# Two output projections whose tokens are multiplied as 512 and 32 instead of as 272 and 272

## The chip, the core and the metric

The kernel runs on one core of a Trainium2 chip. The core has a matrix engine (TensorE; PE in the profile, with PEld for its loads of weights), a vector engine (DVE), a scalar engine (ACT), GpSimd (POOL) and a queue engine (SP). Each engine runs its own list of instructions in order, and semaphores tie the lists together. The metric is the device time of one execution in microseconds, the median of several runs. Before the change it is 3966.67 us (three runs, 3966.28 to 3976.24).

## The reference

One inference step of a two-layer encoder on 512 tokens of a prompt and 32 tokens of a running sample, 544 tokens in all, each of 1024 numbers in float32. Layer 0 is a feed-forward block, a pair of attention mixers (A: top-k sparse, B: forgetting attention) and a feed-forward block; layer 1 is a feed-forward block, a gated DeltaNet mixer and a feed-forward block. The two mixers end in one matrix product each, the output projections of the title:

```python
    o = jnp.concatenate([o_a.reshape(B, T, D_A), o_b.reshape(B, T, D_B)], axis=-1)
    y = o @ w['ab_w_out']                 # (T, 1024) @ (1024, 1024), layer 0
...
    y = o.reshape(B, T, H_C * DV_C).astype(h.dtype) @ w['gdn_w_out']   # layer 1
...
def add_branch(x, y, g, gate, weight):
    return x + weight * gate[:, None, :] * rms_norm(y, g)
```

Prompt and sample are computed apart in the reference. In the kernel they lie side by side as columns 0 to 511 (`0:TP`) and 512 to 543 (`TP:T`) of one activation array, since a projection treats all tokens alike.

## The kernel before, in words

Activations are held as [128 partitions, 8 blocks of features, 544 tokens]; the features lie on the partitions. A matrix product of 1024 by 1024 is done in eight **units**, one for each block of 128 output features. A unit walks over k, the eight blocks of input features. To get near float32 accuracy from the matrix engine's faster float32r format, weights and activations are both split into a high and a low part (`w_hi`, `w_lo`; `h_hi`, `h_lo`), and each k takes three products: w_hi by h_hi, w_hi by h_lo, w_lo by h_hi. The weights (128 by 128) are the stationary operand and are loaded again for every matmul; the tokens are the moving operand. A matmul writes at most 512 columns (one bank of PSUM), so the 544 tokens are multiplied in two pieces. Before, these are two halves of 272 (`HT`), in two neighbouring banks. So one k of one unit is six matmuls of 272 columns, called a **k-step** below, and a unit is 48 matmuls.

`unit` (line 567) is one unit. `first_pair` (line 581) does the first two units of a product interleaved, with the second four k behind the first, so that the matmuls can begin while the later activations are still being made. `product` (line 664) is a first pair and then a hardware loop over pairs of units. The output projections are `product(FIRST["ab_out"], ...)` and `product(FIRST["gdn_out"], ...)`, four pairs each. The feed-forward blocks and the two input projections use the same `unit` and `first_pair`.

The order around a projection is set by queues and semaphores alone:

- SP loads the weights of a pair of units (1 MB) into `raw`; POOL splits each unit's weights into `w_hi[:, u]` (line 491) and `w_lo[:, u]` (line 494). There are two such buffers, one for each parity u of the unit, so POOL may split unit n only when the matmuls of unit n-2 are over (`unit_done`).
- PE waits for the split and for the unit's two banks to be free (`bank_free[u]`); there are two pairs of banks.
- DVE copies the finished 544 columns out of PSUM into `y` in one instruction (line 1632, in `y_copied`), frees the banks, and adds up the squares for the norm (lines 1590 and 1593) that ACT has made from `y` (line 1068).
- After the eighth unit: the last copy, ACT's last square, DVE's last sum, two matmuls that sum over the partitions (`y_sum`, line 609), the reciprocal root on ACT, the residual add on DVE and POOL, and then the next norm and the next feed-forward block. PE has nothing else to do meanwhile.

Of the kernel before, what the change touches and what calls it, by code (L numbers as in the profile page):

```python
# [23 lines left out]
TP, TS = 512, 32  # L24
T = TP + TS
HT = T // 2
# [12 lines left out]
NH = 8  # L39
TOPK_P, TOPK_S = 128, 136  # L40
GROUPS = ((0, TP), (TP, T))

DVE_TILES = KD - len(POOL_TILES)
FFN_PAIRS = KB * (KD + KD // 2)
# [2 lines left out]
OUT_PAIRS = KD // 2  # L47
# [15 lines left out]
def first_pairs():  # L63

    at, out = 0, {}
    for name, n in (("ffn0", FFN_PAIRS), ("ab_in", AB_PAIRS), ("ab_out", OUT_PAIRS), ("ffn1", FFN_PAIRS),
                    ("ffn2", FFN_PAIRS), ("gdn_in", GDN_PAIRS), ("gdn_out", OUT_PAIRS), ("ffn3", FFN_PAIRS)):
        out[name] = at
        at += n
    assert at == PAIRS and PAIRS % 2 == 0  # L70
    return out


FIRST = first_pairs()
# [43 lines left out]
def build(nc, io):  # L118
    with ExitStack() as ctx:
        def sb(name, shape, dt=F32):  # L120
            return ctx.enter_context(nc.sbuf_tensor(name, shape, dt))

        def sem(name):
            return ctx.enter_context(nc.semaphore(name))
# [7 lines left out]
        h_hi = sb("h_hi", [P, KD, T], F32R)  # L132
        h_lo = sb("h_lo", [P, KD, T], F32R)
# [31 lines left out]
        y = cut("k t", k=KD, t=T)  # L165
# [82 lines left out]
        psum = ctx.enter_context(nc.psum_tensor("psum", [P, 8, 512], F32))  # L248

        def halves(bank):  # L250

            return psum[:, bank:bank + 2, 0:HT]

        def split(ap):
            return ap.rearrange("p (b t) -> p b t", b=2)
# [8 lines left out]
        bank_free = [sem("bank_free0"), sem("bank_free1")]  # L264
# [53 lines left out]
        o_ready = sem("o_ready")  # L318
# [60 lines left out]
        g_ready = sem("g_ready")  # L379
# [7 lines left out]
        items = []  # L387
# [148 lines left out]
        def _(pe):  # L536
# [27 lines left out]
                if part == 3:  # L564
                    mm.then_inc(ada_turned, 1)

            def unit(u, n, hi, lo, ready=None, tail_ready=None):

                pe.wait_ge(w_split, 2 * n + u + 1)
                pe.wait_ge(bank_free[u], n + 1)  # L570
                for k in range(KD):
                    if ready:
                        ready(k)
                    for b in range(2):
                        w = slice(k * P, (k + 1) * P)
                        t = slice(b * HT, (b + 1) * HT)
                        for i, (a, m) in enumerate(((w_hi, hi), (w_hi, lo), (w_lo, hi))):
                            mm = pe.matmul(psum[:, 2 * u + b, 0:HT], a[:, u, w], m[:, k, t],  # L578
                                           start=(k == 0 and i == 0), stop=(k == KD - 1 and i == 2))
                mm.then_inc(unit_done, 1)  # L580

            def first_pair(n, hi, lo, ready):


                for u in range(2):
                    pe.wait_ge(bank_free[u], n + 1)
                pe.wait_ge(w_split, 2 * n + 2)
                lag = KD // 2
                for step in range(KD + lag):
                    for u in range(2):  # L590
                        k = step - lag * u
                        if not 0 <= k < KD:
                            continue
                        if u == 0:
                            ready(k)
                        for b in range(2):
                            w = slice(k * P, (k + 1) * P)
                            t = slice(b * HT, (b + 1) * HT)
                            for i, (a, m) in enumerate(((w_hi, hi), (w_hi, lo), (w_lo, hi))):
                                mm = pe.matmul(psum[:, 2 * u + b, 0:HT], a[:, u, w], m[:, k, t],  # L600
                                               start=(k == 0 and i == 0), stop=(k == KD - 1 and i == 2))
                        if k == KD - 1:
                            mm.then_inc(unit_done, 1)

            def y_sum(n):

                pe.wait_ge(sq_summed, KD * (n + 1))
                for b in range(2):
                    mm = pe.matmul(psum[:, 4 + b, 0:HT], ones[:], tmp[:, 0, b * HT:(b + 1) * HT], start=True, stop=True)
                mm.then_inc(y_sq_total, 1)  # L610
# [9 lines left out]
            def ffn(f, n0, n_pre):  # L620
                def gate_up(n):
                    unit(0, n, h_hi, h_lo)
                    unit(1, n, h_hi, h_lo)
# [37 lines left out]
            y_sum(1)  # L661
            norm_sum(2)

            def product(first, pairs, hi, lo, ready=None):
                if ready:
                    first_pair(first, hi, lo, ready)
                with pe.Fori(first + bool(ready), first + pairs) as n:
                    unit(0, n, hi, lo)
                    unit(1, n, hi, lo)

            def rel_bias():

# [135 lines left out]
            def attention(mixer):  # L808
                e0 = first_item[mixer]
                for s in range(e0, e0 + n_items + 3):  # L810
                    if s < e0 + n_items:
                        logits(s)
                    if e0 <= s - 2 < e0 + n_items:
                        turn_probs(s - 2)
                    if e0 <= s - 3:
                        values(s - 3)
# [19 lines left out]
            pe.wait_ge(p_turn_ready, n_items)  # L836
            turn_values("B", n0)
            attention("B")
            product(FIRST["ab_out"], OUT_PAIRS, h_hi, h_lo, lambda k: pe.wait_ge(o_ready, len(items) // 2))
            y_sum(3)  # L840
            norm_sum(4)
            ffn(1, FIRST["ffn1"], 2)
# [164 lines left out]
            def gated_norm_sums():  # L1007
                pe.wait_ge(state_new, len(steps))
                for h in range(NH):
                    pe.wait_ge(g_sq_ready, h + 1)  # L1010
                    if h >= 2:
                        pe.wait_ge(g_ln_done, h - 1)
                    for b in range(2):
                        mm = pe.matmul(psum[:, 4 + 2 * (h % 2) + b, 0:HT], ones[:], g_sq[:, h % 2, b * HT:(b + 1) * HT],
                                       start=True, stop=True)
                    mm.then_inc(g_sq_summed, 1)
# [28 lines left out]
                if n >= 2:  # L1045
                    recur_os(n - 2)
            gated_norm_sums()
            product(FIRST["gdn_out"], OUT_PAIRS, h_hi, h_lo, lambda k: pe.wait_ge(g_ready, k + 1))
            y_sum(9)
            norm_sum(10)  # L1050
            ffn(3, FIRST["ffn3"], 5)
# [5 lines left out]
        def _(act):  # L1057
# [16 lines left out]
            def gated(n, k):  # L1074

                act.wait_ge(sq_ready, KD * n + k + 1)
                for g, (a, b) in enumerate(GROUPS):
                    op = act.activation(y[:, k, a:b], y[:, k, a:b], ACT.Copy, scale=gate_out[:, n // 2, k, g:g + 1])
# [27 lines left out]
            def modulate(n, sub):  # L1106

                for k in range(KD):
# [4 lines left out]
                    for to in (h32[:, k % 2], h_hi[:, k])[:2 - k % 2]:  # L1113
                        for g, (a, b) in enumerate(GROUPS):
                            op = act.activation(to[:, a:b], tmp[:, k % 2, a:b], ACT.Identity,
# [111 lines left out]
            def exps(e):  # L1227
                _, i, _ = items[e]
                n = keys_of(i)
                act.wait_ge(max_ready, e + 1)  # L1230
                if e >= 2:
                    act.wait_ge(p_turn_done, e - 1)
                act.activation(probs[:, e % 2, 0:n], neg_logits[:, e % 2, 0:n], ACT.Exp, scale=-1.0,
                               bias=neg_max[:, e % 2:e % 2 + 1], accum_out=p_sum[:, e % 2:e % 2 + 1])\
                    .then_inc(exp_done, 1)
# [267 lines left out]
        def _(dve):  # L1503
# [82 lines left out]
            def y_squares(n, k):  # L1586

                dve.wait_ge(sq_ready, KD * n + k + 1)
                if k == 0:
                    dve.tensor_copy(tmp[:, 0], sq[:, 0]).then_inc(sq_summed, 1)  # L1590
                else:
                    dve.wait_ge(sq_summed, KD * n + k)
                    dve.tensor_tensor(tmp[:, 0], tmp[:, 0], sq[:, k % 2], ALU.add).then_inc(sq_summed, 1)
# [34 lines left out]
            def y_copied(first, n_norm):  # L1628

                for m in range(KD):  # L1630
                    dve.wait_ge(unit_done, 2 * first + m + 1)
                    dve.tensor_copy(split(y[:, m]), halves(2 * (m % 2))).then_inc(bank_free[m % 2], 1)
                    if m:
                        y_squares(n_norm, m - 1)
                y_squares(n_norm, KD - 1)
# [89 lines left out]
            def normal(e):  # L1725
                _, i, _ = items[e]
                n = keys_of(i)
                dve.wait_ge(exp_done, e + 1)
                then(dve.reciprocal(p_inv[:, e % 2:e % 2 + 1], p_sum[:, e % 2:e % 2 + 1]))
                dve.tensor_scalar(probs[:, e % 2, 0:n], probs[:, e % 2, 0:n], p_inv[:, e % 2:e % 2 + 1], None,  # L1730
                                  ALU.mult).then_inc(p_ready, 1)
# [484 lines left out]
```

## Time and profile before

| | before |
|---|---|
| median of three runs | 3966.67 us (3966.28 to 3976.24) |
| span of the profiled execution | 3966.7 us |
| PE matmul busy | 3697.3 us (93%), 26506 matmuls |
| PE weight loads busy | 3441.6 us (87%), 26506 loads |
| POOL busy | 2197.0 us (55%) |
| DVE busy | 1991.0 us (50%) |
| output projection of layer 0 | 1228.72 to 1279.9 us of the span |
| output projection of layer 1 | 3270.93 to 3320.9 us of the span |

The profile is one execution. The busy time of a matmul is modelled up to the end of its pipeline, so busy times of neighbours overlap, and the price of one in a stream is the distance between two starts, not its duration. The granted clock (PEclk) is 1.00 at 2.4 GHz and 0.50 at 1.2 GHz.

### The profile page before, as it was taken

The page shows a single profiled execution, that of the slowest core. Times are in us where ns is not written, and L with a number is a line of the kernel's source. Part 1 is how long each engine was busy: PE and PEld are TensorE (multiplying, and loading weights), DVE is VectorE, ACT ScalarE, POOL GpSimd, SP SyncE. Part 2 cuts the span into 40 slices and gives each one's busy share as a digit, 9 for nine tenths or more (in the row PEclk, how much of TensorE's full clock was granted, in tenths as well). Part 3 has the DMA queues.
Part 4 walks back from the last instruction along what each step waited for, and adds up shares of the span by engine and source line. Part 5 has one row for each costly group of instructions (what it writes and reads, how often), then busy time and mean ns, then how long its engine had stood idle before and what let it go on. Part 6 is the DMA issues. An engine that isn't in the chain of part 4 may idle for free.

```text
span 3966.7 us, 63424 instructions
## 1 busy us (share of the span) xinstructions
PE 3697.3 (93%) x26506; PEld 3441.6 (87%) x26506; DVE 1991.0 (50%) x2200; ACT 580.2 (15%) x1157; POOL 2197.0 (55%) x956
## 2 busy tenths in 40 slices
PE   6999999899999899999899999989889997999997
PEld 3999999778567899999789999978878777999997
DVE  5734636549533737356553443566765335322334
ACT  2000000321332200000210000042132123000001
POOL 3767767556003567667666777756600005777775
PEclk9999999899789999999899999989999658999998
DMA  5333323243001324223122232212300001222221
GB/s 204 136 108 111 136 101 118 78 107 131 7 22 43 106 97 144 106 106 140 64 95 101 105 113 100 101 56 75 79 9 1 1 1 54 85 87 93 85 85 65
DMA packets 80752, 342.75 MB, mean 86 GB/s; under 512 B 13960, under 2 KB 17544, under 8 KB 50936
## 3 DMA queue, kind: packets, MB, share of 16 engines
q1 hardware_dynamic: 36976, 248.02, 17.6%
q10 hardware_dynamic: 43656, 93.04, 7.3%
q8 instruction: 86, 1.41, 0.1%
q14 instruction: 34, 0.28, 0.0%
HBM read 329.93 MB, written 11.11 MB: 86 GB/s over the span
## 4 chain that ended last, share of the span: by engine, by line
PE 74%; issue 12%; POOL 6%; DVE 5%; ACT 2%; ACTq 1%; POOLq 0%; DVEq 0%
PE psum L578 61%; POOL w_lo L494 3%; POOL w_hi L491 2%; PE psum L562 2%; DVE arena L1532 1%; PE psum L1001 1%; PE psum L983 1%; PE psum L943 1%; PE psum L955 1%; PE psum L1004 1%; PE psum L1002 1%; PE psum L958 1%; ACTq L1141 1%; PE psum L545 1%; PE psum L616 1%
## 5 line engine op out<-in xcount | busy, mean ns | idle before, releaser
L491 POOL TENSOR_TENSOR w_hi<-raw,one_col 128x1024 fp32r<-128x1024 f32 x464 | 934.7, 2014 | 1682.9 <-PE psum L600 829.4
L578 PE MATMUL psum<-h_hi,w_hi 128*128 128x272 f32 x5120 | 1489.5, 291 | 21.9 <-POOL w_lo L494 16.1
L578 PE MATMUL psum<-h_hi,w_lo 128*128 128x272 f32 x5120 | 1481.5, 289 | 0.0
L578 PE MATMUL psum<-h_lo,w_hi 128*128 128x272 f32 x5120 | 1477.8, 289 | 0.0
L494 POOL TENSOR_TENSOR w_lo<-raw,w_hi 128x1024 fp32r<-128x1024 f32 x464 | 1221.2, 2632 | 36.4
L578 PEld LDWEIGHTS psum<-h_hi,w_hi 128*128 128x128 f32 x5120 | 965.2, 189 | 43.1 <-issue 42.0
L578 PEld LDWEIGHTS psum<-h_lo,w_hi 128*128 128x128 f32 x5120 | 965.4, 189 | 0.2 <-issue 0.2
L578 PEld LDWEIGHTS psum<-h_hi,w_lo 128*128 128x128 f32 x5120 | 964.5, 188 | 0.0
L578 PE MATMUL psum<-hid_hi,w_hi 128*128 128x272 f32 x2048 | 607.4, 297 | 0.6
L578 PE MATMUL psum<-hid_hi,w_lo 128*128 128x272 f32 x2048 | 600.1, 293 | 0.0
L578 PE MATMUL psum<-hid_lo,w_hi 128*128 128x272 f32 x2048 | 598.0, 292 | 0.0
L1603 DVE TENSOR_TENSOR arena<-arena,psum 128x544 f32<-128x544 f32 x128 | 92.3, 721 | 655.8 <-PE psum L578 635.9
L1615 DVE TENSOR_TENSOR arena<-arena,psum 128x544 f32<-128x544 f32 x128 | 92.1, 720 | 643.9 <-PE psum L578 643.9
L578 PEld LDWEIGHTS psum<-hid_hi,w_hi 128*128 128x128 f32 x2048 | 394.5, 193 | 3.4 <-issue 1.9
L578 PEld LDWEIGHTS psum<-hid_lo,w_hi 128*128 128x128 f32 x2048 | 394.5, 193 | 0.0
L578 PEld LDWEIGHTS psum<-hid_hi,w_lo 128*128 128x128 f32 x2048 | 393.4, 192 | 0.0
L1135 ACT ACTIVATE arena<-psum 128x544 f32<-128x544 f32 x128 | 80.0, 625 | 2096.2 <-PE psum L578 2092.0
L1532 DVE SCALAR_TENSOR_TENSOR arena<-arena,c_t 128x1536 f32<-128x1536 f32 (+1 forms) x182 | 368.3, 2064 | 0.0
L1608 DVE TENSOR_TENSOR hid_lo<-arena,hid_hi 128x544 fp32r<-128x544 f32 x128 | 358.4, 2800 | 4.4
L1606 DVE CAST hid_hi<-arena 128x544 fp32r<-128x544 f32 x128 | 193.3, 1510 | 4.4
L600 PE MATMUL psum<-h_hi,w_hi 128*128 128x272 f32 x256 | 84.1, 329 | 40.7 <-DVE h_lo L1583 39.2
L562 PEld LDWEIGHTS psum<-ones,arena 128*128 128x128 f32 x528 | 72.3, 214 | 38.5 <-DVE arena L1532 37.6
(284 smaller groups left out, 3328.3 us busy)
## 6 DMA issues: line engine op xcount, KB each, us to landing
raw<-in_w_stream SPq DMA_DIRECT2D x232, 1024.0 KB, 4.8
arena<-in_ada_w ACTq DMA_DIRECT2D x72, 768.0 KB, 5.6
arena<-in_ada_w ACTq DMA_DIRECT2D x32, 384.0 KB, 4.3
spare<-in_ada_w ACTq DMA_DIRECT2D x5, 768.0 KB, 16.9
rel_spread<-arena ACTq DMA_DIRECT2D x1, 3072.0 KB
spare_h<-in_ada_w ACTq DMA_DIRECT2D x3, 768.0 KB, 15.7
x<-in_x_t SPq DMA_DIRECT2D x1, 2176.0 KB, 18.6
out_y_t<-x SPq DMA_DIRECT2D x1, 2176.0 KB, 7.0
```

Of the source, the lines that this page charges most:

```text
L491: pool.tensor_tensor(w_hi[:, u], raw[:, s, u], one_col[:].broadcast_to([P, D]), ALU.mult)\
L494: pool.tensor_tensor(w_lo[:, u], raw[:, s, u], w_hi[:, u].bitcast(F32), ALU.subtract)\
L545: mm = pe.matmul(psum[0:2, b, :], c_t[:, k, :], ada_second[k][:, b * 512:(b + 1) * 512], start=(k == 0), stop=(k == KD - 1))
L562: mm = pe.matmul(psum[:, 7, 2 * t + g:2 * t + g + 1], ada_sum[:, g, t * P:(t + 1) * P], ones[:, 0:1], start=True, stop=True)
L578: mm = pe.matmul(psum[:, 2 * u + b, 0:HT], a[:, u, w], m[:, k, t], start=(k == 0 and i == 0), stop=(k == KD - 1 and i == 2))
L600: mm = pe.matmul(psum[:, 2 * u + b, 0:HT], a[:, u, w], m[:, k, t], start=(k == 0 and i == 0), stop=(k == KD - 1 and i == 2))
L1135: act.activation(split(silu[:, j % 2]), halves(0), ACT.Silu).then_inc(bank_free[0], 1)
L1532: op = dve.scalar_tensor_tensor(ada_sum[:, g, 0:n], ada_w[:, k, 0:n], c_t[:, k, g:g + 1], ada_sum[:, g, 0:n], ALU.mult, ALU.add)
L1603: dve.tensor_tensor(split(h32[:, j % 2]), split(silu[:, j % 2]), halves(2), ALU.mult)\
L1606: dve.tensor_copy(hid_hi[:, j], h32[:, j % 2]).then_inc(hid_rounded, 1)
L1608: dve.tensor_tensor(hid_lo[:, j], h32[:, j % 2], hid_hi[:, j].bitcast(F32), ALU.subtract)\
L1615: dve.tensor_tensor(split(y[:, m]), split(y[:, m]), halves(2 * (m % 2)), ALU.add)\
```

## The change

A constant `HALVES = ((0, HT), (HT, T))` is added beside the existing `GROUPS = ((0, TP), (TP, T))`. `unit`, `first_pair` and `product` take the cut as a parameter, with the halves as the default; both output projections pass `GROUPS`. So there a k-step is three matmuls of 512 columns and then three of 32, with the same weights as before. DVE's copy out of PSUM becomes two, since the two pieces no longer have one length. All other products keep the halves.

```diff
-                    for b in range(2):
+                    for b, (t0, t1) in enumerate(parts):
                         w = slice(k * P, (k + 1) * P)
-                        t = slice(b * HT, (b + 1) * HT)
+                        t = slice(t0, t1)
                         for i, (a, m) in enumerate(((w_hi, hi), (w_hi, lo), (w_lo, hi))):
-                            mm = pe.matmul(psum[:, 2 * u + b, 0:HT], a[:, u, w], m[:, k, t],
+                            mm = pe.matmul(psum[:, 2 * u + b, 0:t1 - t0], a[:, u, w], m[:, k, t],
...
-            product(FIRST["ab_out"], OUT_PAIRS, h_hi, h_lo, lambda k: pe.wait_ge(o_ready, len(items) // 2))
+            product(FIRST["ab_out"], OUT_PAIRS, h_hi, h_lo, lambda k: pe.wait_ge(o_ready, len(items) // 2), GROUPS)
...
-            product(FIRST["gdn_out"], OUT_PAIRS, h_hi, h_lo, lambda k: pe.wait_ge(g_ready, k + 1))
+            product(FIRST["gdn_out"], OUT_PAIRS, h_hi, h_lo, lambda k: pe.wait_ge(g_ready, k + 1), GROUPS)
...
                     dve.wait_ge(unit_done, 2 * first + m + 1)
-                    dve.tensor_copy(split(y[:, m]), halves(2 * (m % 2))).then_inc(bank_free[m % 2], 1)
+                    dve.tensor_copy(y[:, m, 0:TP], psum[:, 2 * (m % 2), 0:TP])
+                    dve.tensor_copy(y[:, m, TP:T], psum[:, 2 * (m % 2) + 1, 0:TS]).then_inc(bank_free[m % 2], 1)
```

On PE, at the start of the first pair of the projection of layer 0 (line 600), behind the last matmuls of attention, the list reads before:

```order
L803 MATMUL psum<-arena,spare 64x32 x40
L600 MATMUL psum<-h_hi,w_hi 128x272
L600 MATMUL psum<-h_lo,w_hi 128x272
L600 MATMUL psum<-h_hi,w_lo 128x272
L600 MATMUL psum<-h_hi,w_hi 128x272
L600 MATMUL psum<-h_lo,w_hi 128x272
L600 MATMUL psum<-h_hi,w_lo 128x272
```

and after (line numbers one higher):

```order
L804 MATMUL psum<-arena,spare 64x32 x40
L601 MATMUL psum<-h_hi,w_hi 128x512
L601 MATMUL psum<-h_lo,w_hi 128x512
L601 MATMUL psum<-h_hi,w_lo 128x512
L601 MATMUL psum<-h_hi,w_hi 128x32
L601 MATMUL psum<-h_lo,w_hi 128x32
L601 MATMUL psum<-h_hi,w_lo 128x32
```

Nothing is moved: number and order of the matmuls stay, and in each k-step 240 columns go from each matmul of the second three to one of the first three. On DVE, in the middle of the same projection (copies of finished units and sums of squares), the list reads before:

```order
L1632 COPY arena<-psum 128x544 [waits unit_done]
L1593 TENSOR_TENSOR arena<-arena 128x544 [waits sq_summed,sq_ready]
L1632 COPY arena<-psum 128x544 [waits unit_done]
L1593 TENSOR_TENSOR arena<-arena 128x544 [waits sq_summed,sq_ready]
L1632 COPY arena<-psum 128x544 [waits unit_done]
```

and after:

```order
L1633 COPY arena<-psum 128x512 [waits unit_done]
L1634 COPY arena<-psum 128x32
L1594 TENSOR_TENSOR arena<-arena 128x544 [waits sq_summed,sq_ready]
L1633 COPY arena<-psum 128x512 [waits unit_done]
L1634 COPY arena<-psum 128x32
```

Here each unit has one DVE instruction more, of 32 columns, and the banks are freed behind it.

## Rows read from the trace of the kernel before

**Rows 1.** The page's busy time (us, share of the span, instructions), and its chain by engine.

```profile
PE 3697.3 (93%) x26506; PEld 3441.6 (87%) x26506; DVE 1991.0 (50%) x2200; ACT 580.2 (15%) x1157; POOL 2197.0 (55%) x956
...
PE 74%; issue 12%; POOL 6%; DVE 5%; ACT 2%; ACTq 1%; POOLq 0%; DVEq 0%
```

**Rows 2.** Windows: from:to, length; busy us (xcount) of PE, PEld, DVE, ACT, POOL; PEclk, DMA, GB/s.

```profile
1228.72:1279.90 51.18, 50.38 (x384) 50.10 (x384) 16.36 (x13) 9.56 (x19) 31.81 (x14) 0.96 0.17 62
3270.93:3320.90 49.97, 49.03 (x386) 48.55 (x384) 20.76 (x24) 11.35 (x22) 32.02 (x14) 1.00 0.25 85
...
1244.00:1278.00 34.00, 34.00 (x271) 34.00 (x271) 14.35 (x11) 8.38 (x18) 26.01 (x12) 1.00 0.25 93
1228.70:1232.40 3.70, 3.68 (x16) 3.70 (x17) 0.00 (x0) 0.00 (x0) 0.00 (x0) 0.50 0.02 4
```

**Rows 3.** Timeline, DVE, projection of layer 0: start, length, instruction, idle before and its releaser.

```profile
1227.95 0.29 DVE L1743 CAST h_hi<-psum 128x128 fp32r<-128x128 f32 x1 [9.72 <-PE psum L803]
...
1249.83 0.72 DVE L1632 COPY arena<-psum 128x544 f32<-128x544 f32 x1 [4.33 <-PE psum L578]
...
1280.09 0.73 DVE L1632 COPY arena<-psum 128x544 f32<-128x544 f32 x1 [3.47 <-PE psum L578]
```

**Rows 4.** Timeline, POOL, one unit of that projection.

```profile
1274.15 1.90 POOL L491 TENSOR_TENSOR w_hi<-raw,one_col 128x1024 fp32r<-128x1024 f32 x1 [1.33 <-PE psum L578]
1276.12 2.75 POOL L494 TENSOR_TENSOR w_lo<-raw,w_hi 128x1024 fp32r<-128x1024 f32 x1
```

**Rows 5.** Timeline, PE, start of that projection at a granted clock of 0.50.

```profile
1229.08 0.43 PE L600 MATMUL psum<-h_lo,w_hi 128*128 128x272 f32 x1
1229.31 0.43 PE L600 MATMUL psum<-h_hi,w_lo 128*128 128x272 f32 x1
```

**Rows 6.** Timeline, PE, a stream of float32 matmuls of 512 columns.

```profile
53.65 7.89 PE L545 MATMUL psum<-spare_h,c_t 128*2 128x512 f32 x18
```

**Rows 7.** Source L545: durations in ns (min/median/max) of the 512-column matmuls.

```profile
L545 PE MATMUL psum<-spare_h,c_t x18: 592/592/592, 53.6 to 60.9; 128*2 128x512 f32 x18
```

**Rows 8.** Timeline, PE, matmuls of one column with 128x128 weights, granted 1.00, then 0.50.

```profile
220.62 1.40 PE L562 MATMUL psum<-ones,arena 128*128 128x1 f32 x12
...
189.89 2.72 PE L562 MATMUL psum<-ones,arena 128*128 128x1 f32 x12 [4.08 <-DVE arena L1532]
192.47 0.57 PE L578 MATMUL psum<-hid_hi,w_hi 128*128 128x272 f32 x1
```

**Rows 9.** Timeline, PEld, the loads where the float32r products follow (granted 1.00, then 0.50).

```profile
221.85 0.19 PEld L578 LDWEIGHTS psum<-hid_hi,w_hi 128*128 128x128 f32 x1
221.96 0.19 PEld L578 LDWEIGHTS psum<-hid_lo,w_hi 128*128 128x128 f32 x1
...
192.40 0.33 PEld L578 LDWEIGHTS psum<-hid_hi,w_hi 128*128 128x128 f32 x1
192.62 0.33 PEld L578 LDWEIGHTS psum<-hid_lo,w_hi 128*128 128x128 f32 x1
```

**Rows 10.** Source: loads of L600 (float32r) and L795 (float32), matmuls of L562.

```profile
L600 PEld LDWEIGHTS psum<-h_hi,w_hi x256: 186/188/330, 74.4 to 3367.8; 128*128 128x128 f32 x128
...
L562 PE MATMUL psum<-ones,arena x528: 167/250/374, 61.5 to 2586.5; 128*128 128x1 f32 x176
...
L795 PEld LDWEIGHTS psum<-arena,spare x320: 132/137/231, 994.1 to 1217.2; 128*64 128x64 f32 x160
```

**Rows 11.** Timeline and source: short matmuls with 64 columns of weights, and with 32.

```profile
1219.16 8.76 PE L803 MATMUL psum<-arena,spare 128*64 128x32 f32 x80 [0.88 <-ACT arena L1246]
...
1207.17 0.22 PE L753 MATMUL psum<-arena 64*32 64x32 f32 x2
...
L753 PE MATMUL psum<-arena x32: 189/190/193, 1086.6 to 1212.5; 64*32 64x32 f32 x32
```

**Rows 12.** Windows in attention and in the DeltaNet recurrence.

```profile
1195.00:1207.00 12.00, 12.00 (x73) 7.23 (x72) 4.77 (x16) 3.89 (x9) 0.00 (x0) 1.00 0.00 0
3072.00:3225.00 153.00, 148.67 (x652) 114.34 (x652) 50.37 (x166) 25.52 (x104) 0.00 (x0) 0.61 0.00 1
```

More of the change, by code:

```diff
@@ L41 @@
 GROUPS = ((0, TP), (TP, T))
+HALVES = ((0, HT), (HT, T))
 DVE_TILES = KD - len(POOL_TILES)
@@ L565, in ada_total, with unit @@
                     mm.then_inc(ada_turned, 1)
-            def unit(u, n, hi, lo, ready=None, tail_ready=None):
+            def unit(u, n, hi, lo, ready=None, parts=HALVES):
                 pe.wait_ge(w_split, 2 * n + u + 1)
@@ L573, in unit, with first_pair @@
                         ready(k)
-                    for b in range(2):
+                    for b, (t0, t1) in enumerate(parts):
                         w = slice(k * P, (k + 1) * P)
-                        t = slice(b * HT, (b + 1) * HT)
+                        t = slice(t0, t1)
                         for i, (a, m) in enumerate(((w_hi, hi), (w_hi, lo), (w_lo, hi))):
-                            mm = pe.matmul(psum[:, 2 * u + b, 0:HT], a[:, u, w], m[:, k, t],
+                            mm = pe.matmul(psum[:, 2 * u + b, 0:t1 - t0], a[:, u, w], m[:, k, t],
                                            start=(k == 0 and i == 0), stop=(k == KD - 1 and i == 2))
                 mm.then_inc(unit_done, 1)
-            def first_pair(n, hi, lo, ready):
+            def first_pair(n, hi, lo, ready, parts=HALVES):
                 for u in range(2):
@@ L595, in first_pair @@
                             ready(k)
-                        for b in range(2):
+                        for b, (t0, t1) in enumerate(parts):
                             w = slice(k * P, (k + 1) * P)
-                            t = slice(b * HT, (b + 1) * HT)
+                            t = slice(t0, t1)
                             for i, (a, m) in enumerate(((w_hi, hi), (w_hi, lo), (w_lo, hi))):
-                                mm = pe.matmul(psum[:, 2 * u + b, 0:HT], a[:, u, w], m[:, k, t],
+                                mm = pe.matmul(psum[:, 2 * u + b, 0:t1 - t0], a[:, u, w], m[:, k, t],
                                                start=(k == 0 and i == 0), stop=(k == KD - 1 and i == 2))
@@ L662, in _, with product @@
             norm_sum(2)
-            def product(first, pairs, hi, lo, ready=None):
+            def product(first, pairs, hi, lo, ready=None, parts=HALVES):
                 if ready:
-                    first_pair(first, hi, lo, ready)
+                    first_pair(first, hi, lo, ready, parts)
                 with pe.Fori(first + bool(ready), first + pairs) as n:
-                    unit(0, n, hi, lo)
-                    unit(1, n, hi, lo)
+                    unit(0, n, hi, lo, parts=parts)
+                    unit(1, n, hi, lo, parts=parts)
             def rel_bias():
```

## The prediction

> **What bounds the kernel now.** I read the page's busy times first. PE stands at 93% and its weight loads at 87%, and the chain of waits gives 74% of the span to PE against 6% to POOL and 5% to DVE [rows 1]. So what PE does in a projection is on the path unless something else ends last there. The windows of the two projections settle that: PE and PEld are busy for 50.38 and 50.10 of 51.18 us and for 49.03 and 48.55 of 49.97 us, 384 matmuls of the projection each (two records more in the second belong to the norm sums ahead of it), while POOL has 31.8 us of work and DVE 16 to 21 [rows 2]. DVE waits 3.47 us for PE in front of each unit's copy [rows 3], and POOL needs 1.90 + 2.75 us for a unit's weights and then waits 1.33 us for PE [rows 4]. Both are held by PE, so a PE that is faster or slower here moves the end one for one. With 93% busy one might think that only columns count, but PEld is as full as PE: each matmul brings its own weights, and a load is covered only while a matmul before it streams long enough. That is the question of this change.
>
> **The pace now.** Between two copies of DVE, five units apart, lie 1280.09 - 1249.83 = 30.26 us [rows 3]: 6.05 us a unit of 48 matmuls, or 126 ns from one start to the next, at a granted clock of 1.00 (2.4 GHz). The window in the middle gives the same, 34.00 us for 271 records, 125.5 ns [rows 2]. At 0.50 (1.2 GHz) the distance is 227 ns [rows 5], which is 272 columns at 1.2 GHz with nothing added. So one column costs 0.833 ns there and 0.417 ns at the full clock, and 126 ns is 113.3 ns of columns and 12.8 ns of something else. A k-step is 6 x 126.1 = 757 ns at the full clock.
>
> **The columns that move cost nothing.** The three long matmuls take 240 columns more each, 100 ns: 226 ns a start. The three short ones have 240 columns less. If only columns and the fixed 12.8 ns counted, they would take 26 ns each, and the k-step would stay at 3 x 226 + 3 x 26 = 757 ns.
>
> **The floor under a short matmul.** It can't start before its weights are in. What a stream of nearly empty matmuls with 128x128 weights costs is in the trace: twelve of one column. At the half clock the matmul behind them starts (192.47 - 189.89) / 12 = 215 ns later per matmul [rows 8]. At the full clock they end 1.40 us after the first one's start [rows 8]; with the first ended after 0.17 us (the shortest duration of the line, rows 10), eleven intervals of (1.40 - 0.17) / 11 = 112 ns are left. Those weights are float32. That float32r weights cost the same is seen where the projections' kind of matmul follows: two loads of w_hi start at 221.85 and 221.96, 0.11 us apart, and at 192.40 and 192.62, 0.22 us apart at the half clock [rows 9]. The durations agree: 64 columns of float32 take 137 ns, and the 56 more that 64 further ones cost (half of 112) make 193; 128 float32r columns take 188 [rows 10]. I take 112 ns at the full clock and 215 at the half one.
>
> So a k-step becomes 3 x 226 + 3 x 112 = 1,014 ns, 257 ns more (86 ns for each short matmul); at the half clock 3 x 427 + 3 x 215 = 1,926 ns against 1,360.
>
> **The sum.** A projection has 8 units x 8 k = 64 k-steps. Layer 1 runs at 1.00 throughout [rows 2]: 64 x 0.257 = +16.5 us. Layer 0 begins with 3.6 us at 0.50, sixteen matmuls [rows 2], 2.7 k-steps; after the change the same time at 0.50 holds 1.9. Before: 3.6 + 61.3 x 0.757 = 50.0 us; after: 3.6 + 62.1 x 1.014 = 66.6 us; +16.6 us. The idle time of about 1 us where PE enters the loop stays in both.
>
> **DVE's second copy.** Out of PSUM, 128 columns take 0.29 us and 544 take 0.72 [rows 3], that is 0.155 us and 1.03 ns a column. Two copies of 512 and 32 are 0.68 + 0.19 = 0.88 us, 0.15 more (bounds: nothing, and a whole further copy of 0.72). Seven of the eight are hidden: DVE waits 3.47 us for PE before each, and will wait more. The eighth stands on the path, since nothing runs on PE while the norm is made: 2 x 0.15 = +0.3 us, at most 1.4. POOL's split of a unit, 4.7 us, is covered by a unit of 8.1 us as it was by 6.05; its wait for PE grows from 1.33 to some 3.4 us. SP's loads of weights come at the pace of the splits. No wait and no queue entry is added elsewhere. The input of the second projection is made by DVE one k after another; PE asks for each later than before, so nothing new waits.
>
> Sum: 16.5 + 16.6 + 0.3 = 33.4 us on a span of 3966.7 us, which is also the median of the runs: **4000 us**.
>
> **What is unsure in it.** (a) The 12.8 ns beside the columns could belong to a load that shares the array with a matmul of its own length, and vanish for a long one. Float32 matmuls of 512 columns stand (7.89 - 0.592) / 17 = 429 ns apart [rows 6, 7], 2.4 over their columns (two clocks a column). With 216 for a long one the sum falls by 10 x 384 = 3.8 us. (b) It could grow with the columns: 126 / 272 x 512 = 237 ns, +4.2 us. (c) The 126 ns might itself be the distance of two float32r loads: a short matmul would then cost 126, +5.4 us. (d) Everything behind a projection comes later, and so meets the changes of the clock elsewhere. The stretch of 3.6 us at 0.50 that one projection has and the other has not is worth 1.8 us; two such, either way: 3.6. The forecast's own range is thus 3993 to 4013.
>
> **Rivals.**
>
> *Float32r weights load at half the price.* For it: float32r columns stream in half the time of float32 ones (0.417 against 429 / 512 = 0.84 ns), and weights might too; short matmuls with 64-column loads stand no more than 8.76 / 80 = 110 ns apart at the half clock, where 128-column loads stand at 215 [rows 8, 11], so at the full clock half the columns would give near 56 ns. Against it: the starts and durations of the float32r loads. The k-step would be 3 x 226 + 3 x 56 = 846 ns, +11.4 us in all: 3978. Chance 0.06.
>
> *Loads run ahead, and the change isn't slower.* The long matmuls leave room for three loads; if PE fetched them early, the short matmuls would follow each other at some 28 ns, as two with 32-column weights do (0.22 - 0.19 us) [rows 11]. With 216 ns for a long one a k-step is 732 ns: -25 ns x 128 = -3.2 us, 3964, within what can't be told from no change. It decides from 36 ns on: below that a short matmul makes the projection no slower. Against it: the twelve one-column matmuls had the same chance to have loads ahead after a stream of float32r products, and they took a full load each [rows 8]. Chance 0.05. The Trainium skill, TensorE: Matmul & The Clock Gate, section "Wait — 56ns, not 53.3ns?", says that start-to-start never falls below about 25 ns however small the matmul, and gives 25 ns for 32 columns; by that the change would cost nothing. It is a figure without a load in front of each matmul as far as the trace bears it out.
>
> *A long matmul costs less than its columns.* If neighbouring matmuls overlapped, so that a long one stood no further off than a 272 does now, the k-step would be 3 x 126 + 3 x 112 = 714 ns: -43 ns x 128 = -5.5 us, 3961. Against it: 227 ns for 272 columns at 1.2 GHz and 429 ns for 512 float32 columns, both the full price. Chance 0.02. The same page, section "Back-to-back issue gap", has sustained spacings of about 131 ns at 512 columns and 81 at 128; by those the k-step would be 636 ns and the time near 3951. The trace disagrees: 126 ns at 272 columns is already above what lies between the two.
>
> *The granted clock falls in the projections.* A stretch can be almost wholly busy on PE and still be granted little: in the recurrence 148.67 of 153 us are busy at 0.61; against that, attention holds 1.00 with loads for only 7.23 of 12 us [rows 12]. Half of the new matmuls are short. At 0.50 throughout both projections, 126 k-steps would cost 0.91 us more each: +115 us, 4115. Chance 0.04.
>
> **How the numbers follow.** Forecast 0.83. A measurement here can tell about 0.3%, 12 us. Slower by more: the forecast, the clock and a part of the first rival, which ends on the line: 0.88. Within: the rest of it, and the two that gain 3 to 6 us: 0.10. Faster: 0.02. The range goes down to the first rival, and up a little beyond the forecast's own: 3977 to 4014.
>
> **What would show it.** In the profile after, the two windows should last about 68 and 66.5 us; DVE's copies in mid-projection should start 8.1 us apart; three starts 226 ns apart should be followed by three 112 ns apart, also where a record's start runs ahead of its work; weight loads should be back to back behind the short ones. The 32-column copy should take about 0.2 us. Copies 6.8 us apart mean the first rival, 6.0 or less the next two, a PEclk of 0.5 the last. If the windows grow as said but the time doesn't, then something else held the path, which I exclude.

## The result, and the profile after

| | before | after |
|---|---|---|
| median | 3966.48 us (3966.23 to 3976.24, 4 runs) | 4000.78 us (4000.34 to 4001.17, 4 runs) |
| ratio, 95% interval | | 1.0083 (1.0068 to 1.0097) |
| span of the profiled execution | 3966.7 us | 3999.1 us |
| PE busy, weight loads busy | 3697.3, 3441.6 us | 3731.2, 3459.6 us |

The kernel is slower by 34.3 us; 33.4 were forecast. The two profiled executions differ by 32.4 us. First the windows of the two projections in the profile after (from:to, length; busy us and count of PE, PEld, DVE, ACT, POOL; granted clock, DMA share, GB/s), the answer to [rows 2]:

```profile
1227.40:1296.10 68.70, 67.76 (x384) 58.97 (x384) 16.85 (x23) 9.65 (x20) 32.60 (x15) 0.97 0.13 46
3286.70:3353.80 67.10, 66.25 (x386) 57.73 (x384) 22.83 (x33) 11.38 (x23) 32.50 (x15) 1.00 0.19 63
```

They were 51.18 and 49.97 us long; the new ones reach about 1 us further behind the last matmul, so they are some 16.5 us longer for the same work. The count of matmuls, the POOL work and the granted clock are nearly what they were. DVE's copies of finished units in the projection of layer 0 (start, length, instruction, idle before), the answer to [rows 3]:

```profile
1254.00 0.69 DVE L1633 COPY arena<-psum 128x512 f32<-128x512 f32 x1 [5.94 <-PE psum L579]
1254.61 0.18 DVE L1634 COPY arena<-psum 128x32 f32<-128x32 f32 x1
...
1295.20 0.69 DVE L1633 COPY arena<-psum 128x512 f32<-128x512 f32 x1 [5.66 <-PE psum L579]
```

Five units take 41.20 us, 8.24 each against 6.05: a k-step of 1,030 ns against 757. DVE waits 5.66 us for PE, not 3.47. One k-step on PE in the middle of the same projection, and the first matmul of the next:

```profile
1267.20 0.48 PE L579 MATMUL psum<-h_hi,w_hi 128*128 128x512 f32 x1
1267.52 0.40 PE L579 MATMUL psum<-h_lo,w_hi 128*128 128x512 f32 x1
1267.75 0.40 PE L579 MATMUL psum<-h_hi,w_lo 128*128 128x512 f32 x1
1267.99 0.18 PE L579 MATMUL psum<-h_hi,w_hi 128*128 128x32 f32 x1
1268.02 0.26 PE L579 MATMUL psum<-h_lo,w_hi 128*128 128x32 f32 x1
1268.13 0.26 PE L579 MATMUL psum<-h_hi,w_lo 128*128 128x32 f32 x1
1268.24 0.48 PE L579 MATMUL psum<-h_hi,w_hi 128*128 128x512 f32 x1
```

Here a record's start has to be read with care. The first two short matmuls seem 0.03 us apart, and the first long one takes 0.32 us until the next. A matmul record can begin while the matmul still waits for its weights, and the wait then lies inside it. The loads show it (PEld, same stretch):

```profile
1267.76 0.19 PEld L579 LDWEIGHTS psum<-h_hi,w_hi 128*128 128x128 f32 x1
1268.00 0.19 PEld L579 LDWEIGHTS psum<-h_lo,w_hi 128*128 128x128 f32 x1
1268.11 0.19 PEld L579 LDWEIGHTS psum<-h_hi,w_lo 128*128 128x128 f32 x1
1268.22 0.19 PEld L579 LDWEIGHTS psum<-h_hi,w_hi 128*128 128x128 f32 x1
1268.33 0.19 PEld L579 LDWEIGHTS psum<-h_lo,w_hi 128*128 128x128 f32 x1
1268.57 0.19 PEld L579 LDWEIGHTS psum<-h_hi,w_lo 128*128 128x128 f32 x1
```

Four loads stand 0.11 us apart, three intervals; the others wait for a long matmul, some 0.23 us. The step is three long streams and three loads with nothing under which they could hide. So the three starts 226 ns apart and three 112 ns apart that were forecast are seen in the loads and in the sum, and not in the starts of the matmul records.

By stages, from the first start of one to that of the next: the projection of layer 0, from its first to its 384th matmul start, took 51.05 us and takes 67.51 (+16.5); that of layer 1 took 49.60 and takes 65.95 (+16.3). What stands before the first is 1.3 us shorter, what stands between the two and behind them 0.9 us longer. +32.4 us in all, the difference of the spans.

### The profile page after: what moved, and what is told of

It reads as the page before. It is cut to its first block, busy times and chain, and to the rows that moved or that the text cites. A ratio compares the mean times of both kernels' runs of the same rounds, so it can differ in the third digit from the quotient of the medians.

```text
span 3999.1 us, 63440 instructions
## 1 busy us (share of the span) xinstructions
PE 3731.2 (93%) x26506; PEld 3459.6 (87%) x26506; DVE 1990.6 (50%) x2216; ACT 580.2 (15%) x1157; POOL 2197.0 (55%) x956
## 4 chain that ended last, share of the span: by engine, by line
PE 56%; issue 5%; DVE 4%; POOL 3%; ACT 1%; ACTq 0%; POOLq 0%; DVEq 0%
PE psum L579 44%; POOL w_hi L492 1%; POOL w_lo L495 1%; PE psum L1002 1%; PE psum L984 1%; PE psum L944 1%; PE psum L956 1%; PE psum L1005 1%; PE psum L601 1%; PE psum L563 1%; PE psum L1003 1%; PE psum L959 1%; DVE arena L1533 1%; DVE arena L1855 0%; PE psum L905 0%
## 5 line engine op out<-in xcount | busy, mean ns | idle before, releaser
L579 PE MATMUL psum<-h_hi,w_hi 128*128 128x272 f32 (+1 forms) x5120 | 1496.3, 292 | 20.2 <-POOL w_lo L495 14.4
L579 PE MATMUL psum<-h_hi,w_lo 128*128 128x272 f32 (+1 forms) x5120 | 1486.2, 291 | 0.0
L579 PE MATMUL psum<-h_lo,w_hi 128*128 128x272 f32 (+1 forms) x5120 | 1486.1, 290 | 0.0
L601 PE MATMUL psum<-h_hi,w_hi 128*128 128x272 f32 (+2 forms) x256 | 86.1, 336 | 41.0 <-DVE h_lo L1584 39.4
```

The lines of the kernel that those rows point to most:

```text
L579: mm = pe.matmul(psum[:, 2 * u + b, 0:t1 - t0], a[:, u, w], m[:, k, t], start=(k == 0 and i == 0), stop=(k == KD - 1 and i == 2))
L601: mm = pe.matmul(psum[:, 2 * u + b, 0:t1 - t0], a[:, u, w], m[:, k, t], start=(k == 0 and i == 0), stop=(k == KD - 1 and i == 2))
```

## The experiments

The kernel before was measured again beside each group of runs. Its medians there were 3970.39, 3968.80 and 3968.66 us, with single runs from 3964.4 to 3979.9, against 3966.48 above. So a difference of some 4 us between times of two groups means nothing. The ratios are each to the kernel before of the same group.

### One projection alone

```diff
-            product(FIRST["gdn_out"], ..., lambda k: pe.wait_ge(g_ready, k + 1), GROUPS)
+            product(FIRST["gdn_out"], ..., lambda k: pe.wait_ge(g_ready, k + 1))
```

with the one copy on DVE for this projection.

> Only the projection of layer 0 is cut 512/32; that of layer 1 keeps the halves and one copy on DVE. If each projection carries its own cost to the end (theory: 192 short matmuls each, waiting for their weights), half of the 34.3 us stays: 3983.3 us, between 3981 and 3986. Rival: the cost sits in one of the two or in what comes behind them (clock, norm): 3967 or 4000. The layer-1 window should be back at 49.6 us from the first to the last start.

Measured: 3985.64 us (3982.93 to 3988.51), ratio to before 1.0037 (1.0023 to 1.0051), against 1.0083 for both. Its windows, layer 0 and layer 1:

```profile
1228.70:1297.40 68.70, 67.78 (x384) 59.01 (x384) 16.79 (x23) 9.60 (x20) 32.56 (x15) 0.97 0.13 46
3288.10:3338.80 50.70, 49.05 (x386) 48.57 (x384) 21.47 (x25) 11.38 (x23) 32.67 (x15) 1.00 0.24 84
```

The time lies between the 3981 and 3986 that were expected, and the projection of layer 1 is back at 49.60 us from the first to the last start. The cost is that of two equal parts, each inside its projection.

### Half the weights for a short matmul

```diff
-                        w = slice(k * P, (k + 1) * P)
+                        rows = P // 2 if t1 - t0 == TS else P
+                        w = slice(k * P, k * P + rows)
...
-                            mm = pe.matmul(psum[:, 2 * u + b, 0:t1 - t0], ...
+                            mm = pe.matmul(psum[0:rows, 2 * u + b, 0:t1 - t0], ...
```

> As the changed kernel, but the matmuls of 32 columns use only 64 of their 128 weight columns (the other half of the sample's output features is left out). Their number, their moving columns and everything else stay. Theory (a start waits for the load of its weights, 112 ns for 128 columns, 56 for 64): two of the three intervals behind short matmuls are set by a half load, the third by the full load of the next long one: 56, 56, 112, so 2 x 56 x 128 = 14.3 us less than 4000.8: 3986.5 us. Rival (a floor of the matmul itself, whatever its weights): nothing, 4000.8 us. If all three were halved: 3979.5 us.

Measured: 3988.13 us (3987.61 to 3989.07), 12.7 us less than the changed kernel (14.3 were expected); in the profiles the two projections are 13.3 us shorter together. The loads around one set of short matmuls:

```profile
1262.44 0.13 PEld L580 LDWEIGHTS psum<-h_hi,w_hi 128*64 128x64 f32 x1
1262.67 0.13 PEld L580 LDWEIGHTS psum<-h_lo,w_hi 128*64 128x64 f32 x1
1262.72 0.14 PEld L580 LDWEIGHTS psum<-h_hi,w_lo 128*64 128x64 f32 x1
1262.78 0.19 PEld L580 LDWEIGHTS psum<-h_hi,w_hi 128*128 128x128 f32 x1
1262.89 0.19 PEld L580 LDWEIGHTS psum<-h_lo,w_hi 128*128 128x128 f32 x1
```

0.05 or 0.06, twice, and then 0.11 us: two half loads and the full one of the next long matmul. The distance of DVE's copies gives 923 ns a k-step (7.386 us a unit), 107 less, 53 for each half load. The moving columns and the number of matmuls are unchanged, so it is not a floor that every matmul has. These matmuls also write 64 partitions of PSUM and not 128; that the price is the load's and not that of the writing shows in the starts of the loads above, and in the cuts further down, where up to 200 written columns cost no more than 32.

### Long and short in turns

```diff
-                    for b, (t0, t1) in enumerate(parts):
...
-                        for i, (a, m) in enumerate(((w_hi, hi), (w_hi, lo), (w_lo, hi))):
+                    for b, i in order_of(parts):
```

`order_of` puts the two pieces inside each of the three products in the two output projections, and leaves the order elsewhere.

> As the changed kernel, but in a k-step long and short matmuls alternate (512, 32, 512, 32, 512, 32). Theory (one load ahead and no more): the load for a short one is hidden under the long one, the load for the next long one is exposed behind each short one: three floors of 112 ns as before, 4000.8 us. Rival (several loads can be ahead, and the three shorts in a row only exhausted them): a short one costs 28 ns, 3 x 84 x 128 = 32 us less: 3968.5 us.

Measured: 4055.96 us (4055.19 to 4056.29), ratio 1.0216 (1.0199 to 1.0233): neither of the expected times. The windows tell the two projections apart (two stretches of layer 0, then layer 1):

```profile
1227.00:1231.00 4.00, 3.98 (x13) 3.42 (x14) 0.00 (x0) 0.00 (x0) 0.00 (x0) 0.50 0.02 4
1231.00:1350.20 119.20, 119.05 (x373) 100.78 (x372) 16.05 (x21) 9.55 (x19) 31.73 (x15) 0.50 0.07 27
3340.80:3407.00 66.20, 66.20 (x385) 57.62 (x384) 22.02 (x30) 11.38 (x22) 31.83 (x14) 1.00 0.19 64
```

In layer 1, at 1.00, the projection takes 66.18 us from the first to the last start, as in the changed kernel (65.95). So the load of a short matmul is hidden, the one behind it is not, and loads don't run further ahead: that question is answered as the theory said. In layer 0 the granted clock was 0.50 when the projection began, and it stayed there for all 122.8 us; in the changed kernel it rose 3.6 us after the start. A k-step there takes 1.92 us (two copies of DVE 15.36 us apart), which is the price that was worked out for the half clock, 1.926. The projection of layer 0 is 55.3 us longer than in the changed kernel and the whole kernel 55.2, so the surprise is one missed rise of the clock. Three more kernels asked what misses it.

### The first pair grouped, the loop in turns; and the reverse

Against the kernel in turns, in `first_pair` for the one and in `unit` for the other:

```diff
-            for b, i in order_of(parts):
+            for b, i in [(b, i) for b in range(2) for i in range(3)]:
```

> Long and short matmuls alternate as in the kernel that did, but only in the loop of each projection; the first pair has the three long ones and then the three short ones. In the kernel that alternated throughout, the projection of layer 0 began at a granted clock of 0.5 and stayed there for all its 64 k-steps (1.93 us each), while that of layer 1 began at 1.0 and stayed there (1.04 us each). Theory: the alternating stream doesn't bring the clock up, but doesn't bring it down either. Then the grouped first pair brings it up and the rest stays at 1.0: 4001.5 us, the layer-0 projection about 67.7 us. Rival: the alternating stream lets the clock fall in layer 0: up to 4045 us.

Measured: 4001.26 us (4000.98 to 4002.25), as the theory had it. The first pair of layer 0, then its loop:

```profile
1227.00:1245.00 18.00, 17.20 (x91) 14.78 (x91) 1.37 (x4) 0.66 (x1) 3.59 (x2) 0.87 0.00 1
1245.00:1295.00 50.00, 50.00 (x293) 43.61 (x292) 15.16 (x18) 8.90 (x18) 28.24 (x13) 1.00 0.18 63
```

> The reverse: only the first pair of each projection alternates, the loop has three long and three short. Theory: in layer 0 the clock stays at 0.5 through the 16 k-steps of the first pair and comes up some 4 us into the loop: 14 k-steps at 0.90 us more, and 1.7 us for the first microseconds of the loop: 4000.8 + 14 = 4015 us. Rival (whether the clock rises is a matter of chance or of the place, not of the order): 4001 or 4056 us.

Measured: 4016.79 us (4014.48 to 4018.27), again as the theory had it. Its first pair, the first 3.6 us of the loop, and the loop from 4 us after its start:

```profile
1230.00:1257.00 27.00, 27.00 (x87) 22.89 (x85) 0.79 (x2) 0.66 (x1) 4.26 (x2) 0.50 0.00 0
1257.62:1261.20 3.58, 3.58 (x13) 3.00 (x12) 2.30 (x3) 1.48 (x3) 3.19 (x2) 0.50 0.00 0
1262.00:1300.00 38.00, 38.00 (x223) 33.19 (x222) 10.28 (x12) 5.93 (x12) 18.90 (x9) 1.00 0.19 68
```

In turns, the same six matmuls hold a clock of 1.00 (the loop of the other kernel, layer 1 here) but it doesn't rise from 0.50 under them; in groups of three it rises, 3.6 us after the loop's start. At 0.50 PE is busy for 27.00 of 27.00 us in turns and for 3.58 of 3.58 in groups, and its loads for 85% and 84%, so the busy shares don't tell the two orders apart. Each kernel has one profile, but its four times lie within 4 us of each other, where a missed rise costs 55, so the four runs behave alike.

### The halves in turns

The same edit with both pieces of 272 columns and DVE's two copies.

> The halves of 272 and 272 in both projections, but alternating (first half, second half, first half ...) and with DVE's two copies. Theory (what kept the clock down is the sparse stream of long and short in turns, not the order of the banks or of the weights): the clock rises as before, 3967 us. Rival (the order alone does it, two loads of the same weights behind each other): layer 0 stays at 0.5, 61 k-steps of 1.36 instead of 0.757 us, +37: 4004 us.

Measured: 3968.66 us (3965.57 to 3979.08), ratio 0.9999 (0.9990 to 1.0009); the projection of layer 0 lasted 50.78 us and the clock rose. With two equal pieces the order does nothing to the clock. What makes the difference between long-short in turns and in groups was not taken further.

### No short matmuls

```diff
-            product(FIRST["ab_out"], ..., GROUPS)
+            product(FIRST["ab_out"], ..., GROUPS[:1])
```

and the same in layer 1.

> As the changed kernel without the matmuls of 32 columns (the sample's part of both projections is left out); DVE's copies stay. The k-step is then three long matmuls. By the profile after they take 232 ns each, so 1030 - 696 = 334 ns less in 128 k-steps: 3958 us. If a long matmul is dear only beside short ones and costs its columns and 2.4 ns among its like (216): 3952 us. If it costs 226 as forecast: 3956 us. POOL needs 4.7 us for a unit of 5.6 and should still be hidden.

Measured: 3963.67 us (3960.28 to 3965.08), ratio to before 0.9985 (0.9975 to 0.9994). DVE's copies in layer 0:

```profile
1254.67 0.69 DVE L1633 COPY arena<-psum 128x512 f32<-128x512 f32 x1 [2.99 <-PE psum L579]
...
1276.97 0.69 DVE L1633 COPY arena<-psum 128x512 f32<-128x512 f32 x1 [2.99 <-PE psum L579]
```

22.30 us for four units: 697 ns a k-step, 232 ns a long matmul, also among its like. The three short ones in the changed kernel are then 1,030 - 697 = 333 ns, 111 each. The time is 5.7 us above the expected 3958. Half of it is idle time where PE enters the loop, 1.4 us in each projection, while the changed kernel has none (its cause is worked out below): the two projections together are 40.2 us shorter than in the changed kernel, not 42.8. Of the rest, 1.3 us stand outside the projections in the profile and 1.6 are the median's distance from the profiled run, both within the 5 us by which the runs of this kernel differ.

### The cut moved: 480, 416, 344, 272

```diff
+CUT = 480
+PIECES = ((0, CUT), (CUT, T))
```

with PIECES in both projections and in DVE's copies.

> Both projections cut at 480 (pieces of 480 and 64 columns), DVE's copies cut alike. Theory (floor): a piece of 64 columns still waits the full 112 ns for its weights, the long one has 32 columns less (13.3 ns) and some less beside them: k-step 3 x (217.6 + 112) = 989 ns, 3995.6 us. Rival (each short matmul pays 86 ns on top of its columns, whatever their number): columns only move, 4000.8 us.

> Cut at 416 (416 and 128 columns). Theory (floor): 128 columns stream in 53 ns, still under 112: k-step 3 x (189.5 + 112) = 905 ns, 3984.8 us. Rival (fixed price on top): 4000.8 us.

> Cut at 344 (344 and 200 columns). Theory (floor): 200 columns stream in 83 ns, with what stands beside them 95, still under 112: k-step 3 x (157.8 + 112) = 809 ns, 3972.6 us. If streaming and loading add up in part near the crossing, more, up to 3977. Rival (fixed price on top): 4000.8 us.

> Cut at 272, the halves of the kernel before, but with DVE's two copies a unit. Theory: the second copy is hidden, 3966.5 to 3967 us. Rival: it is a part of the 34.3 us: up to 2 x 0.72 us more than before, 3968.

Measured in the projection of layer 0. The k-step is read from the distance of DVE's copies. "Long" is the mean distance from the second and from the third long matmul's start to the next start; what is left of the k-step, by three, is "short".

| pieces | median us (expected) | ratio to before | unit us | k-step ns (expected) | long ns | short ns |
|---|---|---|---|---|---|---|
| 512 / 32 | 4000.78 | 1.0083 | 8.24 | 1030 | 231 | 112 |
| 480 / 64 | 3995.12 (3995.6) | 1.0065 (1.0048 to 1.0082) | 7.92 | 990 (989) | 219 | 111 |
| 416 / 128 | 3986.73 (3984.8) | 1.0045 (1.0028 to 1.0061) | 7.22 | 903 (905) | 189 | 112 |
| 344 / 200 | 3974.67 (3972.6) | 1.0011 (1.0002 to 1.0021) | 6.48 | 810 (809) | 158 | 112 |
| 272 / 272, two copies | 3968.04 (3966.5 to 3967) | 1.0002 (0.9993 to 1.0012) | 6.05 | 757 | 126 | 126 |

Three medians are 1 to 2 us above what was expected, as the kernel before is beside them.

DVE's copies at 416 and at 344, from which two of these come:

```profile
1260.41 0.59 DVE L1635 COPY arena<-psum 128x416 f32<-128x416 f32 x1 [4.63 <-PE psum L581]
...
1289.31 0.59 DVE L1635 COPY arena<-psum 128x416 f32<-128x416 f32 x1 [4.64 <-PE psum L581]
```

```profile
1255.43 0.52 DVE L1635 COPY arena<-psum 128x344 f32<-128x344 f32 x1 [3.90 <-PE psum L581]
...
1281.35 0.52 DVE L1635 COPY arena<-psum 128x344 f32<-128x344 f32 x1 [3.90 <-PE psum L581]
```

At 344 the loads show the floor directly, 0.11 or 0.12 us apart behind the pieces of 200 columns and 0.16 behind a long one:

```profile
1262.20 0.19 PEld L581 LDWEIGHTS psum<-h_lo,w_hi 128*128 128x128 f32 x1
1262.31 0.19 PEld L581 LDWEIGHTS psum<-h_hi,w_lo 128*128 128x128 f32 x1
1262.42 0.19 PEld L581 LDWEIGHTS psum<-h_hi,w_hi 128*128 128x128 f32 x1
1262.54 0.19 PEld L581 LDWEIGHTS psum<-h_lo,w_hi 128*128 128x128 f32 x1
1262.70 0.19 PEld L581 LDWEIGHTS psum<-h_hi,w_lo 128*128 128x128 f32 x1
```

A short piece of 32, 64, 128 or 200 columns costs the same, 111 to 112 ns. A fixed price on top of the columns would have left the cuts at 480, 416 and 344 at 4000.8. The second copy on DVE costs nothing that can be measured. None of the cuts beats the even one.

## Why the prediction was right, step by step

**The bound.** PE sets the end of a projection, one for one: the two projections grew by 16.5 and 16.3 us with nearly equal work on the other engines, DVE waits longer for PE (5.66 us), and one projection alone gave about half.

**The columns that move cost nothing.** Nearly. A long matmul was put at 226 ns and takes 232; 18 ns a k-step, 2.3 us in 128. The 12.8 ns beside the columns is not a constant: between 272 and 512 columns the distance grows by some 106 ns in 240 columns, 0.44 ns each where a column at 2.4 GHz is 0.417. Of the three readings in the prediction, (b), that it grows with the columns, is the nearest (237 were its upper end); (a) and (c) are out, since a long one costs 232 among its like too and a short one 111, not 126.

**The floor.** Put at 112 ns, 111 measured. It came from matmuls of one column in another stage and from two loads 0.11 us apart [rows 8, 9]; the half-weight kernel shows that the load is its cause, the moved cut that it doesn't depend on the short piece's length.

**The half clock.** 1,926 ns a k-step were worked out from bounds, and the kernel in turns, which ran a whole projection so, gave 1,920.

**What was off.** The idle time of about 1 us where PE enters the loop was said to stay. It is gone in both projections at 512/32, 2.1 us less, which nearly cancels the 2.3 us of the long matmuls. The prediction had looked at POOL's split in the loop, where a unit covers it, and not behind the first pair. There POOL may begin the split for the loop's first unit when the matmuls of unit 0 are over, and PE then has five k-steps of unit 1 left. Before, in layer 0, POOL's split, released by PE, and the matmul that waited for it:

```profile
1238.98 1.89 POOL L491 TENSOR_TENSOR w_hi<-raw,one_col 128x1024 fp32r<-128x1024 f32 x1 [258.46 <-PE psum L600]
1240.96 2.39 POOL L494 TENSOR_TENSOR w_lo<-raw,w_hi 128x1024 fp32r<-128x1024 f32 x1
1243.48 0.38 PE L578 MATMUL psum<-h_hi,w_hi 128*128 128x272 f32 x1 [0.80 <-POOL w_lo L494]
```

and after, where the split is done before PE asks:

```profile
1242.63 2.38 POOL L495 TENSOR_TENSOR w_lo<-raw,w_hi 128x1024 fp32r<-128x1024 f32 x1
1245.57 0.48 PE L579 MATMUL psum<-h_hi,w_hi 128*128 128x512 f32 x1
```

The time that PE loses there in layer 0 (over steady k-steps) is 1.05 us at a k-step of 757 ns, 0.76 at 810, 0.29 at 903, 0.16 at 923 (the half-weight kernel), 1.38 at 697 (no short matmuls), and none at 990 and 1,030. Five k-steps and the lost time are 4.8 to 4.9 us wherever some is lost: it is POOL's chain that ends there, and slower matmuls cover it.

DVE's second copy was to cost 0.15 us at each end. The copy pair takes (1254.61 - 1254.00) + 0.18 = 0.79 us, not 0.88, and from the last matmul's start to the matmul that sums over the partitions it is 5.73 us after and 5.75 before: nothing. So the sum of 33.4 us hit closer than its terms did, and that it lies within 1 us of the 34.3 by the medians is in part luck: single runs of the kernel before differ by 10 us, and the two profiles by 32.4.

**The rivals.** Loads at half the price: out (0.11 us apart in the profile after). Its argument had misread a row: the 8.76 us of short matmuls [rows 11] were called a stretch at the half clock, but the clock fell only 3 us into it, and the starts are 58 ns apart before and 107 after, with longer ones between. Loads running ahead: out, a short matmul costs 111 ns and not 28; even when each short matmul follows a long one, the load behind it is exposed. Long matmuls cheaper than their columns: out, 232 ns; the 131 ns at 512 columns that the Trainium skill gives (TensorE: Matmul & The Clock Gate, "Back-to-back issue gap") is met by no float32r run here. The clock: it did not fall, and the prediction never asked whether it would rise in layer 0, which it took over from before (3.6 us at 0.50); that this held was luck as far as the prediction goes. With the same matmuls in another order the clock was what decided, and cost 55 us. The evidence that was set against it, that attention keeps 1.00, speaks of holding a clock and not of raising one.

## What to carry to other kernels

A matmul that brings its own weights costs the longer of its stream and of the next load: here 111 ns for 128 columns of float32r weights at the full clock, as much as some 240 moving columns. So where the moving side has to be cut, as the 544 tokens here, cut it evenly and leave no short rest. Find that floor in the trace of before where a stage has nearly empty matmuls, and check it on the starts of the loads, since the starts of the matmul records mislead there. Where another engine prepares the first unit of a loop, as POOL does here, slower matmuls hide idle time that faster ones would show. And where a stretch begins at the half clock, look whether it rises, in each order that is tried.

## What the hardware showed that was not expected

- At a granted clock of 1.00, float32r matmuls stand 126, 158, 189, 219 and 231 ns apart for 272, 344, 416, 480 and 512 columns, 0.44 ns a column and some 6 ns. At 0.50 it is 227 ns for 272 columns, the columns alone. What takes the extra 6% at the full clock was not found.
- Whether the clock rose from 0.50 depended here on the order of the same matmuls: with long-short in turns it stayed at 0.50 for 122.8 us, with three long and three short it rose in 3.6 us, and the stream in turns held 1.00 once it had it. Equal halves in turns let it rise.
